# Interleaving the first conditioning units with the normalisation and projection that use them

### Which function is being tuned?

```python
mod_l = (silu(c) @ w_ada + b_ada)            # 6 x 1024 values: shift, scale, gate, twice
mod_c = silu(c_ctx) @ w_ada + b_ada
sh1_l, sc1_l, ... = split(mod_l, 6)          # the same for mod_c
hl = rms_norm(xl, norm_mix) * (1 + sc1_l) + sh1_l
hc = rms_norm(xc, norm_mix) * (1 + sc1_c) + sh1_c
... = split(hl @ w_in), split(hc @ w_in)     # first columns made here: mLSTM values and gates
```

### What was edited?

The two `tma0` units are loaded first, then the input in two halves, the small constants, and the conditioning units in the order shift 0, scale 0, shift 1, scale 1 and so on. Each pair gives two feature tiles. TensorE runs one list in which conditioning products, projection rows and folds alternate; VectorE and ScalarE work pair by pair. The first norm's roots are made as columns and spread by matmuls.

```diff
-for _i in range(ADA_FIRST):
+ADA_ORDER = [_part * KT // 2 + _j for _j in range(KT // 2) for _part in range(2)]
+load_all("tma0")
+for _i in ADA_ORDER:
     load_next("ada0", _i)
...
+        def pe_first_fold(pe, x):
+            pe.wait_ge(ada_rows, x + 1)
+            mm = ada_fold(pe, x, ADA_ORDER[x])
+            if x % 2:
+                mm.then_inc(ada_pair, 1)
+        def pe_first_norm(pe):
+            pe.wait_ge(first_add, KT - 1)
+            for tt in range(TA // P):
+                mm = pe.matmul(ps[:, 5, tt:tt + 1], square[:, 0, tt * P:(tt + 1) * P], K("ones")[:, 0:1],
+                               start=(tt == 0), stop=True, skip_group_check=True)
+            mm.then_inc(norm_sum, 1)
+            pe_spread(pe, 0)
+        def pe_first(pe):
+            pe.wait_ge(cond_ready, 2)
+            pe_warm(pe, 3)
...
+            pe.wait_ge(const_in, 16)
+            pe_warm(pe, 14)
+            pe_first_unit(pe, 0)
+            pe_first_fold(pe, 0)
+            pe_first_norm(pe)
+            pe_first_unit(pe, 1)
+            pe_first_fold(pe, 1)
+            bank = pe_group(pe, FIRST_GROUP["tma0"])
+            for j in range(1, KT // 2):
+                pe_first_unit(pe, 2 * j)
+                pe_tma_rows(pe, 0, bank, 2 * j - 2)
+                pe_first_fold(pe, 2 * j)
+                pe_first_unit(pe, 2 * j + 1)
+                pe_tma_rows(pe, 0, bank, 2 * j - 1)
+                pe_first_fold(pe, 2 * j + 1)
+            pe_tma_rows(pe, 0, bank, KT - 2)
+            pe_tma_rows(pe, 0, bank, KT - 1)
+        def act_first(act):
+            act.wait_ge(cond_ready, 2)
+            act_root_ready(act)
+            act_split(act, 2)
+            for m in range(KT):
+                act.wait_ge(x_in[2 * m // KT], 16)
+                act_square(act, 0, m)
+            take_ada(act, 0, 6)
+            act_root(act, 0)
+            take_ada(act, 1, 6)
+            for j in range(KT // 2):
+                act_first_high(act, 2 * j)
+                if j < KT // 2 - 1:
+                    take_ada(act, 2 * j + 2, 6)
+                act_first_high(act, 2 * j + 1)
+                if j < KT // 2 - 1:
+                    take_ada(act, 2 * j + 3, 6)
+                if j == KT // 2 - 2:
+                    act_split(act, FIRST_OF_KIND["fm0"] + 1)
+        def dve_first(dve):
+            dve_split(dve, 2)
+            dve_first_sums(dve)
...
+            for j in range(KT // 2):
+                dve.wait_ge(ada_pair, j + 1)
...             # bias and scale of two tiles, then four scaled pieces, then four low parts
             sp.dma_start(par[:, :], dram["par"]).then_inc(par_in, 16)
             load_unit(sp, 0)
+            load_unit(sp, 1)
+            for x in range(2):
+                sp.dma_start(xT[:, x * KT // 2:(x + 1) * KT // 2, :].rearrange("p k t -> p (k t)"),
+                             dram["x"][:, x * KT // 2 * TA:(x + 1) * KT // 2 * TA]).then_inc(x_in[x], 16)
             sp.dma_start(const[:, 0:COMMON_N], dram["const"][:, 0:COMMON_N]).then_inc(const_in, 16)
...
```

More of the change, by code:

```diff
@@ L271, in ada_at_tile @@
     return range(min(ADA_FIRST, t * ADA_FIRST // ADA_TILES_1), min(ADA_FIRST, (t + 1) * ADA_FIRST // ADA_TILES_1))
-for _i in range(ADA_FIRST):
+ADA_ORDER = [_part * KT // 2 + _j for _j in range(KT // 2) for _part in range(2)]
+load_all("tma0")
+for _i in ADA_ORDER:
     load_next("ada0", _i)
 for _l in range(DEPTH):
-    load_all(f"tma{_l}")
+    if _l:
+        load_all(f"tma{_l}")
     for _i in range(FILL_FROM):
@@ L421 @@
 ADDS = KT - 2
-COLUMN_NORMS = [1, 2, 3, 6, 8]
+COLUMN_NORMS = [0, 1, 2, 3, 6, 8]
 SPREAD = [sum(NORMS[x][1] // T for x in COLUMN_NORMS if x < r) for r in range(len(NORMS))]
@@ L537, in build @@
         tm = work[:, TM_AT:H_IN].rearrange("p (k c) -> p k c", c=TM)
-        par_in, const_in, first_in, x_in, second_in, lora2_in = (sem(f"{x}_in") for x in ("par", "const", "first", "x", "second", "lora2"))
+        par_in, const_in, first_in, second_in, lora2_in = (sem(f"{x}_in") for x in ("par", "const", "first", "second", "lora2"))
+        x_in = [sem(f"x_in{x}") for x in range(2)]
         loaded = [sem(f"loaded{j}") for j in range(RING)]
@@ L781, in dve_first_sums @@
                 dve.tensor_tensor(square[:, 0, :], square[:, 0, :], square[:, square_at(0, m), :], ALU.add).then_inc(first_add, 1)
-        def pe_first_sum(pe):
-            pe.wait_ge(first_add, KT - 1)
-            pe.matmul(ps[:, 5, :], K("ones"), square[:, 0, :], start=True, stop=True).then_inc(norm_sum, 1)
         norm_rc, norm_bc = sem("norm_rc"), sem("norm_bc")
@@ L877, in low_part @@
                     ins.then_inc(h_low, 1)
-            first = FIRST_OF_KIND[f"tma{r // 2}"] if r in (0, 2) else None
+            first = FIRST_OF_KIND["tma1"] if r == 2 else None
             for m in range(KT + 1):
@@ L904, in act_high @@
                     ins.then_inc(h_high, 1)
-                if r == 0 and m == 0:
-                    act_split(act, FIRST_OF_KIND["tma0"] + 2)
                 if r == 1 and 1 <= m + 1 < len(ADA_GAP_BANKS):
@@ L1125, in pe_warm, with pe_first_unit @@
                 pe.matmul(ps[:, 0, 0:COND_N], const[:, cond_at:cond_at + P], const[:, cond_at:cond_at + COND_N], start=True, stop=True)
-        def pe_ada(pe):
+        ada_pair = sem("ada_pair")
+        first_shift, first_scale = (mod[0][:, part * KT:(part + 1) * KT, :] for part in range(2))
+        def pe_first_unit(pe, x):
+            ada_products(pe, x, 6)
+        def pe_first_fold(pe, x):
[3 more added lines that the diff above has]
+                mm.then_inc(ada_pair, 1)
@@ new lines, in act_first_high @@
+        def act_first_high(act, m):
+            for x, (lo, hi) in enumerate(norm_pieces(0)):
+                act.wait_ge(norm_x, 2 * m + x + 1)
+                act.activation(h_in[:, m, 0, lo:hi], scaled_in(m, lo, hi), ACT.Identity, bias=first_shift[:, m, x:x + 1])\
+                    .then_inc(h_high, 1)
+        def dve_first(dve):
+            dve_split(dve, 2)
+            dve_first_sums(dve)
+            dve.wait_ge(norm_rt, 1)
+            dve.reciprocal(root_col[:, 0:TA // P], root_col[:, 0:TA // P]).then_inc(norm_rc, 1)
+            for j in range(KT // 2):
+                pair = slice(2 * j, 2 * j + 2)
+                dve.wait_ge(ada_pair, j + 1)
+                both = lambda v: v.rearrange("p (a m) s -> p a m s", a=2)[:, :, pair, :]
+                sums = ps[:, 7, ADA_FOLD:ADA_FOLD + 4 * KT].rearrange("p (m s) -> p m s", s=2)
+                link(dve.tensor_tensor(both(mod[0][:, 0:2 * KT, :]), both(sums),
+                                       both(C("b_ada0", 0, 2 * KT).unsqueeze(2).broadcast_to([P, 2 * KT, 2])), ALU.add))
+                link(dve.scalar_tensor_tensor(out=scl[0][:, 0, pair, :], in0=first_scale[:, pair, :], scalar=1.0,
+                                              in1=C("norm_mix0", 2 * j, 2).unsqueeze(2).broadcast_to([P, 2, 2]),
+                                              op0=ALU.add, op1=ALU.mult))
+                for m in (2 * j, 2 * j + 1):
+                    for x, (lo, hi) in enumerate(norm_pieces(0)):
+                        if m == 0:
+                            dve.wait_ge(norm_bc, x + 1)
+                        dve.scalar_tensor_tensor(out=scaled_in(m, lo, hi), in0=xT[:, m, lo:hi], scalar=scl[0][:, 0, m, x:x + 1],
+                                                 in1=ps[:, 4 + x, lo:hi], op0=ALU.mult, op1=ALU.mult).then_inc(norm_x, 1)
+                for m in (2 * j, 2 * j + 1):
+                    for x, (lo, hi) in enumerate(norm_pieces(0)):
+                        dve.wait_ge(h_high, 2 * m + x + 1)
+                        dve.scalar_tensor_tensor(out=h_in[:, m, 1, lo:hi], in0=scaled_in(m, lo, hi), scalar=first_shift[:, m, x:x + 1],
+                                                 in1=h_in[:, m, 0, lo:hi], op0=ALU.add, op1=ALU.subtract).then_inc(h_low, 1)
@@ L1240, in dve_last_gates @@
             lo, n = 2 * ADA_GAP, 48 - 2 * ADA_GAP
-            dve.wait_ge(ada_cols, 3)
+            dve.wait_ge(ada_cols, 2)
             dve.tensor_tensor(mod[0][:, lo:, :], ps[:, 7, ADA_FOLD + 2 * lo:ADA_FOLD + 96].rearrange("p (m s) -> p m s", s=2),
@@ L1253, in fm_out, with pe_tma_rows @@
             return ps[:, bank + m, 0:n] if n == TA else ps[:, bank, m * n:(m + 1) * n]
-        def pe_project(pe, layer):
[L1256 to L1269, removed]
+        def pe_tma_rows(pe, layer, bank, k):
+            s = FIRST_OF_KIND[f"tma{layer}"] + 2 * k // KT
+            if k % (KT // 2) == 0:
+                pe_weights(pe, s)
+            pe_h_tile(pe, 2 * layer, k)
+            for tt in range(4):
+                tok = slice(tt * P, (tt + 1) * P)
+                mm = token_tile(pe, ps[:, bank + tt, 0:TMA], s, k % (KT // 2) * TMA, TMA, h_in[:, k, 0, tok],
+                                h_in[:, k, 1, tok], k == 0, k == KT - 1)
+            if k == KT // 2 - 1:
+                mm.then_inc(unit_done, 1)
+            if k == KT - 1:
+                mm.then_inc(group_done, 1)
```

(31 more changed lines are left out.)

### What does the profiler show before the change?

One profiled execution on the slowest core, in us unless ns is written; L12 is line 12 of the kernel. 1 busy time (PEld: TensorE's weight loads), 2 busy tenths in 40 slices (PEclk: granted clock), 3 DMA queues, 4 the chain that ended last, 5 costly groups with the idle time before them and its releaser, 6 DMA issues.

```text
span 1931.5 us, 34598 instructions
## 1 busy us (share of the span) xinstructions
PE 1844.0 (95%) x15074; PEld 1633.0 (85%) x15074; DVE 1148.6 (59%) x1725; ACT 769.9 (40%) x1081; POOL 296.0 (15%) x264
## 2 busy tenths in 40 slices
PE   7999889999999998988999999999999999999998
PEld 5777557778888878857999999999988888899998
DVE  4634665654353337666655486657768777677654
ACT  4432563221122224455434444343455454344332
POOL 0011001999080010100000100003001111000000
PEclk9999999999999999899999999999999999999999
DMA  8244014565353212203555555544431112255552
GB/s 353 88 180 169 23 44 153 195 209 192 130 181 129 88 56 93 82 23 110 175 183 188 184 200 189 181 155 174 145 139 45 46 46 68 89 177 190 179 187 76
DMA packets 40759, 266.24 MB, mean 138 GB/s; under 512 B 4512, under 2 KB 4640, under 8 KB 13344
## 3 DMA queue, kind: packets, MB, share of 16 engines
q1 hardware_dynamic: 35712, 244.10, 35.8%
q0 software_dynamic: 4608, 16.78, 2.7%
q10 hardware_dynamic: 288, 3.15, 0.4%
HBM read 262.96 MB, written 1.05 MB: 137 GB/s over the span
## 4 chain that ended last, share of the span: by engine, by line
PE 78%; DVE 10%; ACT 5%; POOL 4%; issue 2%; DMA 1%; SPq 0%; DVEq 0%; ACTq 0%; POOLq 0%
PE ps L651 19%; PE ps L652 19%; PE ps L653 19%; DVE W L631 3%; POOL work L1201 2%; PE ps L1751 2%; PE ps L1103 1%; POOL work L1202 1%; PE ps L1538 1%; ACT W L622 1%; DMA ring<-w_ada_dram 1%; DVE work L886 1%; PE ps L2496 1%; PE ps L2987 1%; PE ps L657 1%
## 5 line engine op out<-in xcount | busy, mean ns | idle before, releaser
L631 DVE TENSOR_TENSOR W<-ring,W 128x2048 fp32r<-128x2048 f32 (+2 forms) x194 | 442.2, 2281 | 227.5 <-ACT W L622 227.2
L622 ACT ACTIVATE W<-ring 128x2048 fp32r<-128x2048 f32 (+2 forms) x194 | 358.0, 1849 | 111.8 <-PE ps L653 102.7
L651 PE MATMUL ps<-h_lat,W 128*128 128x256 f32 x1088 | 309.9, 285 | 3.6 <-DVE h_lat L920 1.8
L652 PE MATMUL ps<-h_lat,W 128*128 128x256 f32 x1088 | 308.4, 283 | 0.0
L653 PE MATMUL ps<-h_lat,W 128*128 128x256 f32 x1088 | 308.4, 283 | 0.0
L651 PEld LDWEIGHTS ps<-h_lat,W 128*128 128x128 f32 x1088 | 209.5, 193 | 4.7 <-DVE h_lat L920 2.2
L652 PEld LDWEIGHTS ps<-h_lat,W 128*128 128x128 f32 x1088 | 209.5, 193 | 0.3 <-issue 0.2
L653 PEld LDWEIGHTS ps<-h_lat,W 128*128 128x128 f32 x1088 | 209.4, 192 | 0.0
L771 POOL TENSOR_TENSOR work<-work 128x256 f32<-128x256 f32 (+1 forms) x42 | 40.9, 975 | 948.9 <-ACT work L753 763.8
L1082 DVE TENSOR_TENSOR work<-work,ps 128x256 f32<-128x256 f32 (+1 forms) x88 | 43.0, 488 | 180.5 <-ACT work L1057 180.4
L651 PE MATMUL ps<-hidden_lat,W 128*128 128x256 f32 x528 | 149.4, 283 | 0.0
(11 more groups left out here) (416 smaller groups left out, 4269.5 us busy)
## 6 DMA issues: line engine op xcount, KB each, us to landing
ring<-w_up_dram SPq DMA_DIRECT2D x88, 1024.0 KB, 4.9
ring<-w_down_dram SPq DMA_DIRECT2D x43, 1024.0 KB, 4.9
ring<-w_ada_dram SPq DMA_DIRECT2D x32, 1024.0 KB, 6.4
work<-w_ada_dram POOLq DMA_DIRECT2D x32, 512.0 KB, 4.0
ring<-w_rkv_dram SPq DMA_DIRECT2D x13, 1024.0 KB, 4.8
ring<-w_fm_dram SPq DMA_DIRECT2D x10, 1024.0 KB, 4.8
ring<-w_out_dram SPq DMA_DIRECT2D x8, 1024.0 KB, 4.9
ring<-w_gates_dram SPq DMA_DIRECT2D x16, 512.0 KB, 3.6
```

Of the source, the lines that this page charges most:

```text
L622: act.activation(slots[SLOT[s]][:, 0, 0:cols], ring[:, u % RING, 0:cols], ACT.Copy).then_inc(w_high, 1)
L631: dve.tensor_tensor(slots[SLOT[s]][:, 1, 0:cols], ring[:, u % RING, 0:cols], slots[SLOT[s]][:, 0, 0:cols], ALU.subtract).then_inc(w_low, 1)
L651: pe.matmul(o, slots[SLOT[s]][:, 0, at:at + cols], high, start=first, stop=False)
L652: pe.matmul(o, slots[SLOT[s]][:, 0, at:at + cols], low, start=False, stop=False)
```

### How long did it take before?

| | |
|---|---|
| median of 3 runs | 1937.08 us |
| the profiled execution | 1933.3 us, span 1931.5 us |
| TensorE busy | 1844.0 us (95%) |
| VectorE, ScalarE, GpSimd busy | 59%, 40%, 15% |
| first 10 us: DMA share | 0.84 at 322 GB/s |
| 10 to 20 us | 1.01 at 430 GB/s |
| 20 to 30 us | 0.97 at 390 GB/s |
| 30 to 40 us: VectorE busy, granted TensorE clock | 9.75 us, 0.77 |

### What happened to the run time?

The kernel now needs 0.77% more time.

The changed kernel took 1947.92 us (median of 13 runs, 1941.98 to 1953.3) against 1934.61 us (13 runs, 1926.69 to 1944.05) for the kernel before on the same chip: ratio 1.0077, 95% interval 1.0058 to 1.0095. It is slower, by 13.3 us between the medians and by 14.9 us by the ratio. The profiled execution took 1948.34 us with a span of 1946.5 us.

A forecast was written before the change was run, and what follows sets the result against it. TensorE's list was taken to set the pace of the start: first release 25, three turns 24 and tail 7.2 make about 56 us against 52.46, 4 us later; so 1941 us, range 1931 to 1950.

The forecast's parts named there:

- That only the start counts: Work after the next unit's first matmul is unchanged, so only what moves that start, 52.46 us before, moves the end.
- The loop and who sets its pace: Interleaved loading, tiles and projection: TensorE's list sets the pace, 24 us in all, more than the 5 us two units load.
- The length of a turn: From one pair's release to the next: VectorE's 3.05 us, then rows, folds and products; about 8.1 us, three times.
- The first release: First tile pair released: constants about 12 us, fourteen filling matmuls 6.4, then 6.5 in series; about 25 us.
- a low clock: At the first release: later than about 25 us if the clock is low after idling ahead of the constants; no size given.
- The tail: Last release to the next unit's first matmul: 4 us of tiles, 2.29 cutting, 0.87 taking out; about 7.2 us.
- The sum: Start of the next unit's first matmul: 25 + 24 + 7.2, about 56 us against 52.46, 4 us later.
- The named way to the other side: If the filling overlaps less than thought: first release at 18 us, loop at 7.5, start at 48 us, time 1932 us.

### Why the forecast of a small loss held, and why the loss was over three times as large

The main cause: TensorE's new list puts the folds that release a pair of tiles behind the projection rows of the pair before, and those rows wait for VectorE. Each turn therefore runs TensorE, VectorE, TensorE in series: the four pairs are released at 28.08, 40.35, 49.97 and 59.70 us, and the first matmul after the projection starts at 66.88 us instead of 52.46. With the next pair's products and folds put ahead of the rows it started at 53.23 us, and the time was 1.0005 of the kernel before (0.9981 to 1.0030) instead of 1.0077.

The forecast was 1941 us, 4 us more than the 1937.08 us of the kernel before, with a range of 1931 to 1950. Its mechanism was right and its size was not: the measured loss is 13.3 us. That the 1947.92 us lie inside the range is partly luck. The kernel before came out at 1934.61 us over 13 runs; from the 1937.08 us that the forecast started from, a start 14.42 us later would have made 1951.5 us.

- **That only the start counts.** Forecast: what moves the first matmul of the next unit moves the end, for all that follows is unchanged. Right: behind it lay 1879.0 us before and 1879.6 us after, in the two profiled executions. That they agree so closely is partly chance, for in the six that were profiled this part took between 1872 and 1880 us.
- **The loop and who sets its pace.** Forecast: the folds stand behind the rows, so TensorE's list and not the DMA sets the pace. Right: no wait of TensorE in the changed kernel names a conditioning load, and the DMA share was 0.28 to 0.73 from 30 to 50 us.
- **The length of a turn.** Forecast: 8.1 us, from 3.05 for VectorE, two tiles of rows at 1.5, two folds at 0.5 and one unit's products at 1.0. This is the term that was mis-sized. The turns took 12.3, 9.6 and 9.7 us, 31.6 in place of 24. The sum was made at the full clock, and the clock did not stay there: it was granted at 0.51 and 0.50 from 30 to 40 us, 1.2 GHz in place of 2.4, and it fell while TensorE idled for 2.03 us behind sparse small products. Matmuls of the rows then started 0.22 us apart in place of 0.13, and a unit's products took 1.93 us in place of 1.07. With filling matmuls in the waits the clock was granted in full, the turns took 8.13, 8.11 and 8.14 us, and the start came 7.45 us earlier. So the sum of the turn was right, and its clock was wrong. The trace of the kernel before held both prices: its projection matmuls started some 0.23 us apart from 36.71 us, behind 3.56 us of idle time, and 0.13 apart only from 42.35 us. The forecast took the lower one alone.
- **The first release.** Forecast: 25 us, measured 28.08. The constants landed behind the input at 13.38 us where 12 was reckoned, and the fourteen filling matmuls took 7.83 us where 6.4 was reckoned, having started after 6.56 us of idle time. The first three of them took 2.93 us, the rate of the first three at the kernel's start and about half of the later rate; the granted clock in the profile's rows reads 1.00 there and does not show it. The forecast had named a low clock here as a risk and left it out of the sum. With the constants loaded first the release came at 24.29 and the start 3.28 us earlier.
- **The tail.** Forecast: 7.2 us from the last release to the next unit's first matmul; measured 66.88 - 59.70 = 7.18 us.
- **The sum.** 25 + 24 + 7.2 was 56 us, 4 us late; it became 28.1 + 31.6 + 7.2 = 66.9, 14.4 us late. The misses are 3.1 us in the first release and 7.6 us in the turns, and nearly all of the latter is the clock: with the waits filled the three turns took 24.4 us.
- **The named way to the other side.** A release at 18 us with turns of 7.5 did not come about; even with the constants first the release was at 24.29.

Clock and order are not two independent causes that share the loss. At the full clock and in the same order 6.97 us of loss stay. With the folds ahead 13.65 of the 14.42 us go, though the clock still fell there (0.83 from 30 to 40 us), because TensorE no longer waits for VectorE. The low clock made a bad order twice as dear. And the better order only brought back the time of the kernel before: with the folds ahead, and with the constants loaded first as well, the DMA share was 0.94 to 0.99 from 30 to 50 us and TensorE was busy for 8.97 to 9.76 of each 10 us, so little was left there to overlap.

The Trainium skill, "TensorE: Matmul & The Clock Gate", section "HAM oscillation — how this bites in real kernels", says that a loop whose matmuls stand between waits for data can start its turns at half the clock, and pay this in every turn. The traces agree in part: the granted clock was 0.50 to 0.84 from 30 to 50 us, and 1.00 once the waits were filled, but in the changed kernel only the first turn's rows started at the low level. In the second and third turn they started 0.13 us apart and slowed to 0.23 within about 1.1 us. The waits here were also only some 2 us long; the section's case has longer ones.

### What carries over to other kernels?

When loading, elementwise work and matmuls are interleaved pair by pair, put the instruction that releases the next pair ahead of the work that waits for this pair; TensorE worked through its list in order here (the fold at 39.46 us stood behind rows that had waited until 31.08), and a release behind a wait turned overlap into a round trip, of 8.1 us at the full clock. Add up a turn across the engines and compare it with the time of the loads that it hides: at the 430 GB/s that the DMA engines moved from 10 to 20 us before the change, two 1 MB units take about 5 us, so a turn of 8 could not hide behind them. And price matmuls in a loop with idle gaps at both clocks: the same rows took 0.13 or 0.22 us per matmul here, and four to six filling matmuls in each wait got the difference back. Untying the loop was worth 13.65 us here and still won nothing over the kernel before, so ask ahead of such a change how full the engines and the DMA are once it works.

### What did the runs show of the hardware that was not expected?

The granted clock fell without a long pause. Between 13.38 and 31.08 us TensorE's longest idle stretch in the changed kernel was 2.03 us, the one just ahead of the rows, and the clock was 0.51 from 30 to 35 us; from 25 to 30 us TensorE had been busy for 3.54 of 5 us, mostly with products of 32 columns of the array and two-column folds. The kernel before idled for up to 1.79 us at a time in its conditioning stage, between the same products but with more filling matmuls, and was granted 1.00 from 10 to 30 us.

The length of the pause alone does not decide it. In the kernel with the constants loaded first, no idle stretch since the first filling matmul at 3.79 us was longer than 1.34 us, and with the folds ahead as well none was longer than 1.15 us; yet both were granted about half the clock from 20 to 25 us. In order: an idle stretch of the kernel before, which kept the full clock; the longest of the kernel with the constants first and its granted clock (third number from the end); the same for the kernel with both edits:

```profile
19.31 1.07 PE L1103 MATMUL ps<-ring,const 128*32 128x256 f32 x16 [1.79 <-DMA ring<-w_ada_dram]
...
15.98 1.07 PE L1100 MATMUL ps<-ring,const 128*32 128x256 f32 x16 [1.34 <-DMA ring<-w_ada_dram]
...
20.00:25.00 5.00, 4.50 (x35) 2.51 (x38) 0.64 (x3) 0.38 (x1) 0.00 (x0) 0.55 0.67 220
...
16.48 1.07 PE L1100 MATMUL ps<-ring,const 128*32 128x256 f32 x16 [1.15 <-DMA ring<-w_ada_dram]
...
20.00:25.00 5.00, 4.39 (x27) 2.74 (x26) 0.18 (x1) 0.26 (x1) 0.00 (x0) 0.50 0.46 187
```

In both the fall came amid the small products, folds and column sums. Which part of that work let the clock fall was not tried apart.
